# Seven Strassen block products for eight in the last half of the contraction of the Fox and band heads

**Profiler page.** One profiled execution on the slowest core, in us unless ns is written; L12 is line 12 of the kernel. 1 busy time (PEld: TensorE's weight loads), 2 busy tenths in 40 slices (PEclk: granted clock), 3 DMA queues, 4 the chain that ended last, 5 costly groups with the idle time before them and its releaser, 6 DMA issues.

```text
span 2030.4 us, 38182 instructions
## 1 busy us (share of the span) xinstructions
PE 1982.9 (98%) x15868; PEld 1958.2 (96%) x15868; DVE 1050.4 (52%) x1649; ACT 704.8 (35%) x1053; POOL 133.2 (7%) x238
## 2 busy tenths in 40 slices
PE   6999999999999999999999999999999999999995
PEld 6999999999999999999999999999999999999995
DVE  6743343333465445777884334334335545566777
ACT  6432232222233233544563232222222322344444
POOL 0110000000000000000001001000000000000000
PEclk9999999999999999999999999999999999999998
DMA  7632232222222222555664223232222222225463
GB/s 303 222 139 96 105 106 80 104 96 92 93 72 97 71 88 90 194 193 185 225 210 150 89 105 107 78 105 85 92 104 89 79 75 82 102 90 193 185 213 136
DMA packets 55051, 254.75 MB, mean 125 GB/s; under 512 B 9469, under 2 KB 19325, under 8 KB 30865
## 3 DMA queue, kind: packets, MB, share of 16 engines
q1 hardware_dynamic: 31184, 202.68, 27.9%
q0 software_dynamic: 13344, 36.51, 5.2%
q10 hardware_dynamic: 10432, 14.29, 1.9%
HBM read 228.36 MB, written 27.70 MB: 126 GB/s over the span
## 4 chain that ended last, share of the span: by engine, by line
PE 94%; DVE 3%; DMA 1%; ACT 1%; issue 1%; SPq 0%; ACTq 0%; DVEq 0%
PE GB L424 62%; PE GB L441 18%; PE AB L470 3%; PE AB L513 3%; PE GB L660 3%; PE AB L481 2%; DMA WR<-in_wt 1%; DVE WL L1034 1%; PE AB L610 1%; ACT WH L718 1%; PE AB L518 0%; PE AB L498 0%; PE AB L521 0%; PE AB L617 0%; DVE OY L1275 0%
## 5 line engine op out<-in xcount | busy, mean ns | idle before, releaser
L424 PE MATMUL GB<-XH,WH 128*128 128x272 f32 x3328 | 965.0, 290 | 0.0
L424 PE MATMUL GB<-XL,WH 128*128 128x272 f32 x3328 | 958.4, 288 | 0.0
L424 PE MATMUL GB<-XH,WL 128*128 128x272 f32 x3328 | 957.9, 288 | 0.0
L424 PEld LDWEIGHTS GB<-XH,WH 128*128 128x128 f32 x3328 | 626.4, 188 | 1.5
L424 PEld LDWEIGHTS GB<-XH,WL 128*128 128x128 f32 x3328 | 626.4, 188 | 0.0
L424 PEld LDWEIGHTS GB<-XL,WH 128*128 128x128 f32 x3328 | 625.3, 188 | 0.0
L718 ACT CAST WH<-WR 128x2048 fp32r<-128x2048 f32 x184 | 351.2, 1909 | 746.6 <-PE GB L424 531.6
L1034 DVE TENSOR_TENSOR WL<-WR,WH 128x2048 fp32r<-128x2048 f32 x184 | 421.3, 2290 | 342.2 <-ACT WH L718 341.9
L441 PE MATMUL GB<-XH,WH 128*128 128x272 f32 x1024 | 296.2, 289 | 4.1 <-DVE WL L1034 4.1
L441 PE MATMUL GB<-XL,WH 128*128 128x272 f32 x1024 | 296.3, 289 | 0.0
L441 PE MATMUL GB<-XH,WL 128*128 128x272 f32 x1024 | 294.1, 287 | 0.0
(11 more groups left out here) (178 smaller groups left out, 1640.9 us busy)
## 6 DMA issues: line engine op xcount, KB each, us to landing
WR<-in_wt SPq DMA_DIRECT2D x184, 1024.0 KB, 4.8
XR<-out POOLq DMA_DIRECT2D x64, 136.0 KB, 2.8
out<-OY ACTq DMA_DIRECT2D x24, 272.0 KB, 2.2
out<-OY ACTq DMA_DIRECT2D x8, 544.0 KB, 5.7
out<-KT POOLq DMA_DIRECT2D x16, 272.0 KB, 2.5
out<-VT POOLq DMA_DIRECT2D x16, 272.0 KB, 2.3
XT<-in_x_t SPq DMA_DIRECT2D x4, 1024.0 KB, 13.5
BI<-nc_rows POOLq DMA_DIRECT2D x8, 400.0 KB, 4.0
```

Source lines behind the costliest of these rows:

```text
L424: mm = pe.matmul(GB[:, 2 * s + hf, 0:HALF], w[:, s, k, :], x[:, k, hf * HALF:(hf + 1) * HALF], start=(k == 0 and i == 0), stop=(k == KC - ...
```

**Starting point.**

- median of 3 runs: 2032.47 us (2031.53 to 2033.11)
- profiled execution: 2032.19 us, span 2030.4 us
- busy share of the span: PE, DVE, ACT, POOL: 98%, 52%, 35%, 7%
- chain that ended last: PE, DVE, DMA, ACT: 94%, 3%, 1%, 1%
- PE stretch 260 to 500 us (heads): busy 240.00 of 240.00 us, granted clock 1.00
- DVE, ACT in the same stretch: busy 87.45, 64.19 us

**Task.**

```python
z = jnp.einsum('btd,de->bte', x, w)                # x: 544 tokens x 2048; w: 2048 x IN_TOTAL
fq, fk, fv, ff, bq, bk, bv, sq, sk, sv, mq, gate = jnp.split(z, ...)
outs = (_fox_prompt(fq, fk, fv, logf), _band_prompt(bq, bk, bv, ...),
        _band_prompt(sq, sk, sv, ...), _cross(mq, mk, mv))
...
o = jnp.concatenate([a.reshape(bsz, t, -1) for a in outs], -1) * jax.nn.silu(gate)
y = jnp.einsum('btd,de->bte', o, w_out)
return _layer_norm(ALPHA * x + y, g, b)            # x of the next layer
```

**Modification.** For the 64 head tiles, two tiles (a row pair A) are multiplied with both token halves together. The first eight chunks of the contraction (d1, d2) stay as four plain products of 24 matmuls. The last eight chunks are cut in two blocks of four, and the 2 x 2 x 2 block products become seven of 12 matmuls each, with sums of weight blocks (s1 to s4) made by VectorE for each pair and sums of blocks of x made by VectorE once in a layer. The sums are split in high and low parts as the blocks are. The results are put together from the banks by VectorE, ScalarE (two copies) and GpSimd (one sum). As the split sums of x take the place of `OY` during the heads, each head's output goes to DRAM (`o_rest`) and comes back after the last head; `cos` and `sin` give their place to other buffers and are loaded for each layer after the heads. The head loops are unrolled.

```diff
+    def two_tiles(l, p, after_p2=None, after_p3=None, after_std21=None):
...
+        pe.wait_ge(b_lo, made(p, "a11"))
...
+        product(weight_block("a11"), *x_block(UPPER, 0), 0)
...
+        product(weight_block("a12"), *x_block(LOWER, 0), 1, stop=False)
+        if after_p2 is not None:
+            after_p2()                                  # scores, in the second pair of a head
+        product(weight_block("d1"), *x_block(FULL, 0), 1, start=False)
...
+        product(weight_block("s1"), *x_diff(0), 2)
...
+        product(weight_block("s3"), *x_diff(1), 3)
+        pe.wait_ge(b_lo, made(p, "s2"))
+        pe.wait_ge(c_copy, copied(p, "p1"))
+        product(weight_block("s2"), *x_diff(2), 0)
+        pe.wait_ge(c_out, taken(p, "c11"))
+        product(weight_block("d2"), *x_block(FULL, 1), 1)
+        pe.wait_ge(c_copy, copied(p, "p5"))
+        product(weight_block("d1"), *x_block(FULL, 1), 2, stop=False)
...
+        product(weight_block("s4"), *x_block(LOWER, 1), 2, start=False)
+        if after_p3 is not None:
+            after_p3()                                  # transposes of the probabilities
+        pe.wait_ge(c_out, taken(p, "v7"))
+        product(weight_block("d2"), *x_block(FULL, 0), 3, stop=False)
+        if after_std21 is not None:
+            after_std21()                               # transposes of V
...
+        product(weight_block("a22"), *x_diff(3), 3, start=False)
...
-                gemm(n, m, 0)
-                gemm(n, m, 1)
-                gemm(n, m, 2, 0)
...
-                scores(g, u, fl=fl)
-                gemm(n, m, 2, 1)
-                gemm(n, m, 3, 0)
-                turn_probs(g, u)
-                turn_v(m + 2)
-                gemm(n, m, 3, 1)
+                two_tiles(l, a)
+                two_tiles(l, b, all_scores, all_probs, all_values)
                 mix(g, u, kl, vu)
```

```diff
+            def x_sums_low(l):
+                dve.wait_ge(o_x, 16 * NG * (2 * l + 1))
+                dve.wait_ge(xl, NG * (2 * l + 1))
+                t1, t3, t2, t4 = (x_piece(i)[0] for i in range(4))
+                dve.tensor_tensor(t1, t3, t1, ALU.subtract).then_inc(x_sums, 1)
...
+                dve.tensor_tensor(t4, t4, t2, ALU.subtract).then_inc(x_sums, 1)
+                for i in range(4):
+                    source, hi_part, lo_part = x_piece(i)
+                    dve.wait_ge(x_thi, 4 * l + i + 1)
+                    dve.tensor_tensor(lo_part, source, hi_part.bitcast(F32), ALU.subtract).then_inc(x_tlo, 1)
...
+            def first_blocks(p):
+                weight_sum(p, "s3")
+                weight_sum(p, "s1")
+                for name in ("s1", "s3", "a11", "d1", "a12"):
+                    block_lo(p, name)
...
+            def second_blocks(p):
+                block_lo(p, "d2")
+                weight_sum(p, "s2")
+                weight_sum(p, "s4")
+                block_lo(p, "s2")
+                block_lo(p, "s4")
+                block_lo(p, "a22")
```

More of the change, by code:

```diff
@@ L325, in encoder_step @@
         zh = sem("zh")
+        raw_a = [sem("raw_a0"), sem("raw_a1")]
+        raw_d = [sem("raw_d0"), sem("raw_d1")]
+        w_sum = sem("w_sum")
+        b_hi = sem("b_hi")
+        b_lo = sem("b_lo")
+        b_pe = sem("b_pe")
+        c_copy = sem("c_copy")
+        c_part = sem("c_part")
+        c_out = sem("c_out")
+        x_sums = sem("x_sums")
+        x_thi = sem("x_thi")
+        x_tlo = sem("x_tlo")
+        q_low = sem("q_low")
+        o_head = sem("o_head")
+        ld_o = sem("ld_o")
+        ld_rope = sem("ld_rope")
         egl = sem("egl")
@@ L523, in mix, with product @@
                 mm.then_inc(pv, 1)
-            def head(g, n, m, u, kl, vu, fl):
-                n, m, u, kl, vu, fl = own(pe, n, m, u, kl, vu, fl)
-                gemm(n, m, 0)
-                gemm(n, m, 1)
-                gemm(n, m, 2, 0)
-                pe.wait_ge(k_low, kl + 1)
-                pe.wait_ge(zf[1], m + 1)
-                scores(g, u, fl=fl)
-                gemm(n, m, 2, 1)
-                gemm(n, m, 3, 0)
-                turn_probs(g, u)
-                turn_v(m + 2)
-                gemm(n, m, 3, 1)
+            def product(weights, x_hi, x_lo, bank, start=True, stop=True):
+                hi_part, lo_part = weights
+                chunks = x_hi.shape[1]
+                for k in range(chunks):
+                    for i, (w, x) in enumerate(((hi_part, x_hi), (lo_part, x_hi), (hi_part, x_lo))):
+                        mm = pe.matmul(GB[:, bank, 0:HALF], w[:, k, :], x[:, k, :], start=(start and k == 0 and i == 0),
+                                       stop=(stop and k == chunks - 1 and i == 2))
+                mm.then_inc(b_pe, 1)
@@ new lines, in head, with all_scores, all_probs, all_values @@
+            def head(g, l, i, u, kl, vu):
+                a, b = l * SW_PAIRS + 2 * i, l * SW_PAIRS + 2 * i + 1
+                def all_scores():
+                    pe.wait_ge(k_low, kl + 1)
+                    pe.wait_ge(q_low, l * 2 * GH + i + 1)
+                    scores(g, u, fl=l + 1)
+                def all_probs():
+                    turn_probs(g, u)
+                def all_values():
+                    pe.wait_ge(c_out, taken(b, "c12"))
+                    turn_v()
+                two_tiles(l, a)
+                two_tiles(l, b, all_scores, all_probs, all_values)
@@ L680, in _ @@
                 pe.wait_ge(tf, (l + 1) * GH + 1)
[L681 to L686, removed]
+                for s in range(2):
+                    pe.wait_ge(zf[s], l * (LT // 2) + MEM_TILES // 2 + 1)
+                for gi, g in enumerate((FOX, BAND)):
+                    for h in range(GH):
+                        i = GH * gi + h
+                        head(g, l, i, l * HEADS + i, l * K_LOADS + i, l * V_UNITS + i)
+                pe.wait_ge(c_out, taken((l + 1) * SW_PAIRS - 1, "c21"))
                 for j in range(PAIRS):
@@ L762, in k_hi, with block_hi @@
                 act.copy(KCH[:, 0:P * cached], KTC[:, 0:P * cached]).then_inc(kh, 1)
[L764 to L773, removed]
+            def block_hi(p, name):
+                freed = {"s1": (p - 1, "p5"), "s3": (p - 1, "p7"), "a11": (p - 1, "p6"), "d1": (p - 1, "std12"),
+                         "a12": (p - 1, "p3"), "d2": (p - 1, "std21"), "a22": (p - 1, "p4"), "s2": (p, "p1"),
+                         "s4": (p, "p2")}[name]
+                if freed[0] >= 0:
+                    act.wait_ge(b_pe, ran(*freed))
+                if name in ("s1", "s2", "s3", "s4"):
+                    act.wait_ge(w_sum, 4 * p + ("s3", "s1", "s2", "s4").index(name) + 1)
+                elif name in ("d1", "d2"):
+                    act.wait_ge(raw_d[name == "d2"], 16 * (p + 1))
+                else:
+                    act.wait_ge(raw_a[name == "a22"], 16 * (p + 1))
+                act.copy(weight_block(name)[0], weight_source(name)).then_inc(b_hi, 1)
@@ new lines, in copy_product, with first_blocks @@
+            def copy_product(p, name):
+                act.wait_ge(b_pe, ran(p, name))
+                if p:
+                    act.wait_ge(c_out, taken(p - 1, "w"))
+                    act.wait_ge(c_part, p)
+                dst, bank = {"p1": (CU, 0), "p5": (CT, 2)}[name]
+                act.copy(dst[:, :], GB[:, bank, 0:HALF]).then_inc(c_copy, 1)
+            def first_blocks(l):
+                p, n = l * SW_PAIRS, l * LT + MEM_TILES
+                act.wait_ge(zd, n)
+                for name in ("s1", "s3", "a11"):
+                    block_hi(p, name)
+                act.wait_ge(zd, n + 1)
+                for name in ("d1", "a12", "d2"):
+                    block_hi(p, name)
@@ new lines, in x_sums_hi, with take_head @@
+            def x_sums_hi(l):
+                act.wait_ge(o_x, 16 * NG * (2 * l + 1))
+                for i in range(4):
+                    act.wait_ge(x_sums, 4 * l + i + 1)
+                    source, hi_part, _ = x_piece(i)
+                    act.copy(hi_part, source).then_inc(x_thi, 1)
+            def take_head(i, u, l):
+                act.wait_ge(pv, 2 * u + 3)
+                if l + i:
+                    act.wait_ge(o_head, 16 * (l * 2 * GH + i))
+                act.copy(OS[:, 0:SEQ], AB[:, 3, :]).then_inc(oe, 1)
+                act.wait_ge(pv, 2 * u + 4)
+                act.copy(OS[:, SEQ:TOK], AB[:, 2, 0:DEC]).then_inc(oe, 1)
@@ new lines, in head @@
+            def head(g, l, i, u, vu, kl):
+                a, b, last = l * SW_PAIRS + 2 * i, l * SW_PAIRS + 2 * i + 1, i == 2 * GH - 1
+                copy_product(a, "p1")
+                block_hi(a, "s2")
+                block_hi(a, "s4")
+                if i == 0:
+                    for s in range(2):
+                        act.wait_ge(o_mk[s], 16 * (GH // 2) * (l + 1))
+                        act.wait_ge(o_mv[s], 16 * ((GH // 2) * (l + 1) + 1))
+                block_hi(a, "a22")
+                copy_product(a, "p5")
+                block_hi(b, "s1")
+                block_hi(b, "s3")
```

(147 more changed lines are left out.)

165 lines of the change are left out of this document (134 added, 31 removed).

**Forecast.** The prediction took TensorE to bound the kernel in the heads, busy for all 240.00 us of the stretch. Its sum was 2032 - 48 (matmuls) + 22 (layer starts) + 4 (stalls) = 2010 us, range 1996 to 2028.

**After the run.** Change in run time: -0.44%.

The changed kernel takes 2023.13 us (median of five runs, 2021.00 to 2026.08) where the kernel before takes 2032.47 us: 0.9956 of it, 95% interval 0.9945 to 0.9968. The forecast was 2010 us with a range of 1996 to 2028: the time lies in the range, but the gain is 9 us and not 22. The profiled execution took 2022.81 us, with a span of 2021.2 us.

What follows compares the result with a forecast made beforehand.

Steps and rivals of the forecast that it cites:

- 384 matmuls fewer are worth 48 us: In the heads: 12 of 192 matmuls go from each of 32 pairs of tiles, at 0.125 us each, saving 48 us.
- The extra work of VectorE and ScalarE fits into the heads, 14 us for VectorE; 4 us of stalls in all: In the heads: VectorE's extra 14 us per head fits its idle time of about 34; 4 us allowed for stalls.
- the stretch that the prediction names: Profiled stretch of the heads: TensorE busy all 240.00 us, VectorE 87; VectorE idle about 34 us of a head's 56.
- The first layer's first product is 10 us late: Layer one's start: sums of x, low parts, weight sums and block splits let the first product start near 99 us, 10 late.
- The forget gate's chain makes s2 3 us late, and the second layer loses 9; both starts give back 22 us: Starts of the layers: forget chain holds VectorE, s2 some 3 us late; with about 9 in layer two, 22 us lost.
- the term for the starts: Starts of both layers: 10 us, some 3 us for s2 and about 9 us in layer two give back 22 us.
- The way to the other side that the prediction named: Results' chain (bank, copy, sum, gate of scores): 16 heads lose 2 us more each, starts 3; about 2048 us; slower 0.08.

**Why the prediction was wrong.**

Main cause of the outcome: the seven products save 47 us over the heads, and 36 us of it are lost at the starts of the two layers, because VectorE prepares the first head's blocks one after another while TensorE waits. With the sums of x left out and the forget gate's chain moved behind the first result, the kernel took 2002.24 us in place of 2023.13: more than half of that loss comes back from these two edits, with every matmul still there.

- "384 matmuls fewer are worth 48 us." Right: a head takes 52.81 us in place of 55.75, 47 us for 16.
- "The extra work of VectorE and ScalarE fits into the heads, 14 us for VectorE; 4 us of stalls in all." It fits, and the 4 us did not come. Over the seven heads behind the first, VectorE's busy time went from 143.64 to 248.94 us, 15 us for a head, and TensorE was busy for all of both stretches. No product of theirs waited. (By the stretch that the prediction names, VectorE had 35 us idle in a head and not 34; nothing hangs on it.)
- "The first layer's first product is 10 us late." Right: 10.5 us. The sums of x and their splits hold VectorE from 85.7 to 95.5 us. Without them the kernel took 2008.21 us, and the first products came 9.2 and 8.4 us earlier.
- "The forget gate's chain makes s2 3 us late, and the second layer loses 9; both starts give back 22 us." This term failed: the starts lost 36 us. The two first products, forecast as 10 + 9 = 19 us late, came 21.8 us late; what follows them in the two first heads, forecast as 3 us, lost 14.4 (8.18 and 6.23).
  - The second layer's first product alone came 11.25 us late. The sums are written over x, and the last store of x, issued at 1063.95 us, took 9.20 us to land where the median of its size is 2.2. So VectorE began them at 1073.2 us with the low parts of x long made (1065.1 us), while TensorE reached the end of the forget gate's products at about 1076 us.
  - The delay was followed to s2 and no further; this is the larger part. The second blocks free the weight slots for the second pair, so the forget gate's 7 us also move its load; that load takes some 8 us, and in VectorE's program the second pair's sums and then the reads of the first pair's results (`u2`, `v7`) come behind it. TensorE waits 3.3 and 2.9 us for `v7`, ahead of the first pair's last plain product (std21), and 1.0 us for s2. With the chain moved, the kernel took 2017.84 us, and the second layer's wait was gone; the first layer's stayed at 2.5 us, since the load then took 12.4 us.
  - The clock was left out. Behind three of the four long waits the granted clock is at 0.50 to 0.57 for a while; behind the first product the next 4 us hold 20 matmuls in place of 34. Some 6 us of the two first heads go this way (72, 60 and 144 matmuls behind the three waits took 10.75, 9.07 and 21.14 us, where a matmul in the heads takes 15.14 / 120 = 0.126 us). Most of it is not a second cost to be added. With the waits ahead of the first products filled by 76 other matmuls each, the 4 us behind the first product held 31 matmuls at 1.00, but TensorE then waited longer for VectorE, and the clock fell behind the next waits instead; std21 began only 0.5 and 1.0 us earlier, and the kernel took 2022.03 us, the same within the intervals (0.9951, 0.9937 to 0.9964, against 0.9956, 0.9945 to 0.9968). Only the slow stretch behind std21 in the first layer, 1.5 us, has no later wait to hide in. The Trainium skill, "TensorE: Matmul & The Clock Gate", Part 1 ("What's actually happening"), has the same two states, 1.2 GHz when idle and 2.4 GHz when busy; the trace agrees, with 0.50 in the waits ahead of the first products and 1.00 in the heads.

The sign and the size of the saving were right; the term for the starts was 14 us too small, and the 4 us of stalls that did not come gave a part of that back. The way to the other side that the prediction named, too little slack in the chain of results, did show in the two first heads, where std21 waited for `v7`, but in none of the other 14.

What stays open: with both edits, some 9 us are still lost at the first layer's start and 5 at the second's. In the first layer part of it is GpSimd's copy of the bias rows (2 x 1280 KB), which makes both the second pair's load and the write of the forget gate's rows behind it late: with that copy moved as well, the first head fell from 61.4 to 55.6 us, but the third head lost 5.9 us to the moved copy, and the time stayed at 2002.96 us. The Trainium skill, "Trainium Kernel Development and Optimization", "Key Constraints", says that the DMA queues of SyncE, ScalarE and GpSimd share the same 16 DMA engines; the trace agrees, with 12.8 us for the load beside the copy and at most 8.4 without it. The copy moved alone took 2030.31 us. Without the copy the load's two transfers landed after 7.0 to 8.0 us where GpSimd's bias and cache loads (656 KB) were issued just ahead of them and after 4.0 to 5.0 us where those came later; no run moved these loads alone, so that they are the reason is likely and not shown. How much of the 5 us in the second layer is the price of the moved chain itself, whose rows the scores then wait for, was not separated.

**What to carry to other kernels.**

A transformation that saves matmuls pays in its steady state and is charged at its entry: cost the entry as a chain on the engine that prepares the operands, and follow it to the second unit, since a late preparation also frees buffers late and so moves the next load. When a wait is found, ask whether TensorE must wait once more behind what follows (here the slow clock): if so, that wait takes it up, and only what lies behind the last wait is a cost of its own. A large copy that is "not urgent" has no free place beside just-in-time loads: moved from one head to another it took 6 us there.

**What was not expected of the hardware.**

A pair of 512 KB loads, issued together, landed after 4.0 to 5.0 us (median of the two; 4.5 us for all loads of that size) with no GpSimd load beside it, after 7.0 to 8.0 us behind bias and cache loads of 656 KB, and after 10.5 and 10.9 us in the midst of a copy of 2 x 1280 KB. A store of 272 KB, whose median is 2.2 us, took 9.20 us to land beside 2 MB of weight loads. A write of 12.5 KB on GpSimd's queue (`nc_rows`) took 11.3 us to land behind that copy and 2.0 us without it.
